# A new front: modulation per channel from transposed weights, and keys of the halo tiles summed as it arrives

### Which function is being tuned?

```python
mod = c @ w_ada + b_ada                          # c: (4, 1024), w_ada: (1024, 3072)
shift, scale, gate = jnp.split(mod, 3, axis=-1)
h = rms_norm(x, norm_g) * (1.0 + scale[:, None, :]) + shift[:, None, :]
proj = h @ w_in                                  # q 512, k 512, v 512, u 512, z 1024
# q and k: RMS norm per head of 64; attention over the own chunk of 64 and 8 chunks before it
a_out = chunk_attention(q, k, v, rel_bias)
p_out = multiscale_pool(u, w_pool, pool_scale)   # trailing means over 2, 4, 8, 16, minus the token
y = jnp.concatenate([a_out, p_out], axis=-1) * jax.nn.silu(z)
x = x + gate[:, None, :] * (y @ w_out)
```

### What does the change do?

The scale and shift parts of `w_ada` come to the chip transposed, so that a channel is a row: DVE multiplies each 128x1024 block by c laid out on all partitions and sums along the row, which leaves the modulation as one column per block of 128 channels. The halo tiles are loaded first, scaled by their own 1/rms in ACT, transposed in PE in f32, and kept with channels on partitions. As each block of 128 channels has its scale and shift, DVE applies them to that block of all four halo tiles at once, and PE adds that block into the keys of all four. For the own tiles PE spreads the columns to rows again, by a ones matrix times a diagonal one. The gate's loads are issued behind the first z weights, its sums move to the end of step 6 and to step 7, and the two matmuls that finish it move down inside step 7. `NMOD` is 16, `NHALO` is 4, `NSTG` is 8.

Queue of the DMA issues of SyncE:

```diff
-            def stage_free(n):
-                m = n - NSTG
-                if m < 0:
-                    return
-                part, kc = m // 8, m % 8
-                if kc in BY_DVE:
-                    sp.wait_ge(S["acc_added"], 3 * part + BY_DVE.index(kc) + 1)
-                elif kc == 7:
-                    sp.wait_ge(S["modsum"], 2 * part + 2)
-                else:
-                    sp.wait_ge(S["chunk_mm"], 4 * part + BY_PE.index(kc) + 1)
-
             def staged(n, src):
-                stage_free(n)
+                if n >= NSTG:
+                    sp.wait_ge(S["mod_sum"], n - NSTG + 1)
                 sp.dma_start(out=stage[n % NSTG], in_=src).then_inc(S["stage_in%d" % (n % NSTG)], 16)
 
+            def load_mod(n):
+                r = (D if n % 2 == 0 else 0) + (n // 2) * 128
+                staged(n, w_modT[r:r + 128, :])
...
             def load_x(j):
-                if j >= XR:
-                    sp.wait_ge(S["h_set"], j - XR + 1)
+                if XR <= j < XR + NHALO:
+                    sp.wait_ge(S["xhat_turned"], j - XR + 1)
+                elif j >= XR:
...
-            sp.dma_start(out=c8[:], in_=c8_d).then_inc(S["c8_in"], 16)
-            for n in range(2):
-                staged(n, w_ada[n * 128:(n + 1) * 128, D:2 * D])
-            sp.wait_ge(S["sums_zero"], 2)
...
-            for n in range(2, 8):
-                staged(n, w_ada[n * 128:(n + 1) * 128, D:2 * D])
-            sp.dma_start(out=ident[:], in_=ident_d).then_inc(S["consts_in"], 16)
...
-            load_x(0)
-            load_x(1)
-            for n in range(8, 16):
-                staged(n, w_ada[(n - 8) * 128:(n - 7) * 128, 0:D])
-            load_x(2)
-            sp.wait_ge(S["k_in0"], 16)
-            load_x(3)
+            sp.dma_start(out=cols[:], in_=cols_d).then_inc(S["cols_in"], 16)
+            sp.dma_start(out=c_row[0:1, :], in_=c_d).then_inc(S["crow_in"], 16)
+            for j in range(NHALO):
+                load_x(j)
+                if j == 0:
+                    sp.dma_start(out=ident[:], in_=ident_d).then_inc(S["consts_in"], 16)
+            for n in range(12):
+                load_mod(n)
+            load_x(4)
+            for n in range(12, NMOD):
+                load_mod(n)
...
             sp.wait_ge(S["v_in0"], 16)
-            load_x(4)
-            sp.wait_ge(S["chunk_mm"], 7)
+            load_x(5)
+            sp.wait_ge(S["mod_sum"], 14)
             for g in range(4):
-                staged(16 + g, w_uT[g * 128:(g + 1) * 128, :])
-            load_x(5)
+                staged(NMOD + g, w_uT[g * 128:(g + 1) * 128, :])
             load_x(6)
-            sp.wait_ge(S["modsum"], 4)
+            sp.wait_ge(S["q_in0"], 16)
+            sp.wait_ge(S["rows_mm"], 1)
             sp.wait_ge(S["x_sq"], 4)
             sp.dma_start(out=biasT[:].rearrange("p a b -> p (a b)"), in_=biasT_d).then_inc(S["bias_in"], 16)
...
             load_x(7)
-            for m in range(4):
+            load_x(8)
+            sp.wait_ge(S["z_in1"], 16)
+            sp.wait_ge(S["halo_hT"], 8)
+            for m in range(8):
                 load_gate(m)
-            sp.wait_ge(S["ng_set"], 1)
-            sp.wait_ge(S["z_in0"], 16)
-            for m in range(4, 8):
-                load_gate(m)
-            load_x(8)
             load_x(9)
             for kc in range(8):
```

TensorE:

```diff
-            def chunk(part, kc):
-                pe.wait_ge(S["stage_in%d" % kc], 16 * (part + 1))
-                for i in range(2):
-                    m = pe.matmul(bank[2 * part + i][:, :], lhsT=cb[:, BY_PE.index(kc), :], rhs=stage[kc][:, i * 512:(i + 1) * 512], start=(kc == 0), stop=(kc == 7))
+            def turn_xhat(j):
+                pe.wait_ge(S["xhat_set"], j + 1)
+                if j >= 2:
+                    pe.wait_ge(S["xhT_set"], j - 1)
+                for kc in range(8):
+                    t = pe.transpose(out=bank[2 * (j % 2) + kc // 4][:, (kc % 4) * 128:(kc % 4 + 1) * 128], in_=xt[j][:, kc * 128:(kc + 1) * 128], identity=identf[:])
+                t.then_inc(S["xhat_turned"], 1)
+
+            def halo_keys(kc):
+                pe.wait_ge(S["halo_hT"], kc + 1)
+                weights(0, 1, kc)
+                for j in range(NHALO):
+                    m = pe.matmul(bank[k_bank(j)][:, :], lhsT=lhs(j, kc), rhs=Wb[:, 1, kc, :], start=(kc == 0), stop=(kc == 7))
                     if kc == 7:
-                        m.then_inc(S["modsum"], 1)
-                if kc < 7:
-                    m.then_inc(S["chunk_mm"], 1)
-
-            def added(part):
-                pe.wait_ge(S["acc_added"], 3 * part + 3)
-                for i in range(2):
-                    pe.matmul(bank[2 * part + i][:, :], lhsT=ones[:], rhs=acc[:, part * D + i * 512:part * D + (i + 1) * 512], start=False, stop=False)
-
-
-            pe.wait_ge(S["cb_set"], 5)
-            chunk(0, 0)
-            pe.wait_ge(S["rows_in"], 16 * 4)
+                        m.then_inc(S["k_mm"], 1)
+                        held[k_bank(j)] = ("kn_set", j + 1)
+
+            def mod_rows(kc):
+                pe.wait_ge(S["diag_set"], 2 * kc + 2)
+                cs = slice((kc % 4) * 128, (kc % 4 + 1) * 128)
+                pe.matmul(O[:, kc // 4, cs], lhsT=ones[:], rhs=diag[:, 2 * kc, :], start=True, stop=True)
+                m = pe.matmul(S_[:, kc // 4, cs], lhsT=ones[:], rhs=diag[:, 2 * kc + 1, :], start=True, stop=True)
+                if kc == 7:
+                    m.then_inc(S["rows_mm"], 1)
+
+            def halo_value(j):
+                if j == 0:
+                    pe.wait_ge(S["gs_set"], 1)
+                elif j >= 2:
+                    pe.wait_ge(S["v_halo"], j - 1)
+                for kc in range(8):
+                    weights(j, 2, kc)
+                    m = pe.matmul(O[:, j % 2, :], lhsT=lhs(j, kc), rhs=Wb[:, 2, kc, :], start=(kc == 0), stop=(kc == 7))
+                m.then_inc(S["v_mm"], 1)
+
+            def key(j):
+                pe.wait_ge(S["hT_set"], no(j))
+                proj(j, 1, k_bank(j), "k_mm", "kn_set", j + 1)
+
+            pe.wait_ge(S["crow_in"], 16)
             pe.wait_ge(S["ones_set"], 1)
             for i in range(2):
-                pe.matmul(O[:, i, :], lhsT=ones[0:1, :], rhs=ng_row[0:1, i * 512:(i + 1) * 512], start=True, stop=True).then_inc(S["ng_mm"], 1)
-            for part in range(2):
-                if part == 1:
-                    chunk(1, 0)
-                chunk(part, 2)
...
-                added(part)
-                chunk(part, 6)
-                chunk(part, 7)
-                for i in range(2):
-                    held[2 * part + i] = (("gs_set", "shift_set")[part], i + 1)
-
...
-            def key(j):
-                pe.wait_ge(S["hT_set"], j + 1)
-                proj(j, 1, k_bank(j), "k_mm", "kn_set", j + 1)
-
-            def value(j):
-                proj(j, 2, at("v", j), "v_mm", "v_halo", j + 1)
-
-            turn_h(0, h_bank(0))
-            turn_h(1, h_bank(1))
-            key(0)
-            turn_h(2, h_bank(2))
-            key(1)
-            key(2)
+                pe.matmul(O[:, i, :], lhsT=ones[0:1, :], rhs=c_row[0:1, i * 512:(i + 1) * 512], start=True, stop=True).then_inc(S["c_mm"], 1)
+            pe.wait_ge(S["identf_set"], 1)
+            for j in range(NHALO):
+                turn_xhat(j)
+            pe.wait_ge(S["c_set"], 1)
+            for kc in range(8):
+                halo_keys(kc)
+                mod_rows(kc)
+            turn_h(NHALO, h_bank(NHALO))
+            halo_value(0)
+            halo_value(1)
             turn_k(0)
-            value(0)
+            halo_value(2)
             turn_k(1)
-            value(1)
-            turn_h(3, h_bank(3))
-            key(3)
+            halo_value(3)
             turn_k(2)
-            value(2)
-            turn_h(4, h_bank(4))
-            value(3)
```

ScalarE:

```diff
+            def scale_xhat(j):
+                act.wait_ge(S["x_rstd"], j + 1)
+                act.activation(out=xt[j][:], in_=xt[j][:], func=AF.Copy, scale=rstd[:, j:j + 1]).then_inc(S["xhat_set"], 1)
+
+            def copy_xhT(j):
+                act.wait_ge(S["xhat_turned"], j + 1)
+                act.activation(out=xhT[:, :, j * 128:(j + 1) * 128], in_=turns[:, 2 * (j % 2):2 * (j % 2) + 2, :].rearrange("p a (k t) -> p (a k) t", t=128), func=AF.Copy).then_inc(S["xhT_set"], 1)
+
             stats(0)
             stats(1)
+            scale_xhat(0)
+            act.wait_ge(S["c_mm"], 2)
+            act.activation(out=c_all[:], in_=O_flat, func=AF.Copy).then_inc(S["c_set"], 1)
             stats(2)
...
+            scale_xhat(1)
+            stats(3)
+            copy_xhT(0)
+            scale_xhat(2)
+            copy_xhT(1)
+            scale_xhat(3)
+            copy_xhT(2)
+            copy_xhT(3)
...
+            act.wait_ge(S["rows_mm"], 1)
+            act.activation(out=shift_row[:], in_=S_flat, func=AF.Copy).then_inc(S["shift_set"], 1)
             square_k(0)
-            copy_hT(2)
```

(180 more changed lines are left out.)

177 lines of the change are left out of this document (75 added, 102 removed).

### What does the profiler show before the change?

One profiled execution on the slowest core, in us unless ns is written; L12 is line 12 of the kernel. 1 busy time (PEld: TensorE's weight loads), 2 busy tenths in 40 slices (PEclk: granted clock), 3 DMA queues, 4 the chain that ended last, 5 costly groups with the idle time before them and its releaser, 6 DMA issues.

```text
span 666.9 us, 17597 instructions; the slowest of 8 cores (660.5 to 666.9 us)
## 1 busy us (share of the span) xinstructions
PE 620.4 (93%) x5980; PEld 349.8 (52%) x5980; DVE 469.2 (70%) x624; ACT 368.2 (55%) x666; POOL 223.9 (34%) x263
## 2 busy tenths in 40 slices
PE   5776989887899999999999999999999999999996
PEld 2232745553455455555555555555555555555553
DVE  4365347687566777777777777777777777777774
ACT  0224676575255655555556666655555555665562
POOL 3024354174433333333333333333333333333210
PEclk9799998998999999999999999999999999999999
DMA  8999995252644454555444544454444454334342
GB/s 235 312 182 293 224 261 201 84 203 86 184 128 127 105 154 91 133 120 166 114 130 115 137 134 135 119 145 127 134 129 134 132 131 135 103 98 104 104 120 95
DMA packets 94622, 97.81 MB, mean 147 GB/s; under 512 B 74820, under 2 KB 75332, under 8 KB 94408
## 3 DMA queue, kind: packets, MB, share of 16 engines
q1 hardware_dynamic: 88632, 75.18, 42.3%
q0 software_dynamic: 5904, 21.50, 11.2%
HBM read 67.69 MB, written 16.78 MB: 127 GB/s over the span
## 4 chain that ended last, share of the span: by engine, by line
PE 66%; DVE 10%; issue 9%; DMA 6%; ACT 4%; POOL 3%; DVEq 1%; ACTq 0%; SPq 0%; POOLq 0%
PE bank L486 25%; PE bank L639 16%; PE bank L502 6%; PE Sc L493 5%; PE O L613 5%; PE Sc L585 3%; DVE sb_shared L1209 2%; DMA sb_shared<-w_ada 2%; PE bank L585 2%; POOL sb_rq L1443 2%; DMA sb_xt<-xh 2%; ACT sb_shared L996 1%; DMA sb_Wb<-w_in 1%; PE bank L685 1%; DVE sb_xt L1146 1%
## 5 line engine op out<-in xcount | busy, mean ns | idle before, releaser
L486 PE MATMUL bank<-sb_Wb,sb_hT 128*128 128x512 bf16 x1152 | 272.9, 381 | 9.8 <-DVE sb_shared L1195 3.1
L486 PEld LDWEIGHTS bank<-sb_Wb,sb_hT 128*128 128x128 bf16 x1152 | 106.4, 98 | 127.7 <-issue 15.7
L1021 ACT ACTIVATE sb_shared<-sb_shared 128x1024 bf16<-128x1024 f32 x96 | 102.6, 1069 | 71.6 <-DVE sb_shared L1209 71.2
L639 PE MATMUL bank<-sb_Wob,sb_late 128*128 128x512 bf16 x496 | 112.9, 379 | 2.0 <-DVE sb_qkn L1181 1.4
L1443 POOL TENSOR_TENSOR sb_rq<-sb_ssq,sb_mhalf 128x8 f32<-128x8 f32 x32 | 58.2, 1818 | 166.7 <-DVE sb_ssq L1158 166.7
L1195 DVE SCALAR_TENSOR_TENSOR sb_shared<-sb_shared,bank 128x512 f32<-128x512 f32 x64 | 44.0, 688 | 52.1 <-ACT sb_shared L996 52.1
L639 PEld LDWEIGHTS bank<-sb_Wob,sb_late 128*128 128x128 bf16 x496 | 46.0, 97 | 56.0 <-issue 3.7
L1449 POOL TENSOR_TENSOR sb_rq<-sb_ssq,sb_mhalf 128x8 f32<-128x8 f32 x36 | 61.5, 1709 | 24.2 <-DVE sb_ssq L1164 24.1
L1236 DVE TENSOR_TENSOR sb_xr<-bank,sb_xr 128x512 f32<-128x512 f32 x64 | 44.2, 691 | 29.3 <-PE bank L639 26.4
L1018 ACT ACTIVATE sb_shared<-Sc,sb_bcol 128x256 bf16<-128x256 f32 x152 | 59.5, 480 | 7.3 <-PE Sc L585 6.2
L502 PEld LDWEIGHTS bank<-sb_hT,sb_Wb 128*128 128x128 bf16 x1024 | 59.4, 98 | 6.2
(11 more groups left out here) (101 smaller groups left out, 768.5 us busy)
## 6 DMA issues: line engine op xcount, KB each, us to landing
sb_xt<-xo SPq DMA_DIRECT2D x32, 512.0 KB, 4.9
sb_xr<-xo SPq DMA_DIRECT2D x32, 512.0 KB, 5.1
out<-sb_xr POOLq DMA_DIRECT2D x31, 512.0 KB, 5.7
sb_shared<-w_ada SPq DMA_DIRECT2D x17, 512.0 KB, 12.9
sb_Wb<-w_in POOLq DMA_DIRECT2D x10, 512.0 KB, 15.6
sb_xt<-xh SPq DMA_DIRECT2D x4, 512.0 KB, 11.6
sb_shared<-w_uT SPq DMA_DIRECT2D x4, 512.0 KB, 7.7
sb_Wob<-w_ada SPq DMA_DIRECT2D x4, 512.0 KB, 35.8
```

Source lines behind the costliest of these rows:

```text
L486: m = pe.matmul(bank[b][:, :], lhsT=hT[j % 3][:, kc, :], rhs=Wb[:, n, kc, :], start=(kc == 0), stop=(kc == 7))
L639: m = pe.matmul(bank[b][:, :], lhsT=yT[j % NYT][:, kc * 128:(kc + 1) * 128], rhs=Wob[:, kc, n * 512:(n + 1) * 512], start=(kc == 0), stop= ...
L1021: act.activation(out=p_of(j, u), in_=sbb[(biased(j, u) - 1) % 2], func=AF.Exp).then_inc(S["p_set"], 1)
```

### What were the times without the change?

| what | value |
|---|---|
| time, median of 3 runs | 669.76 us (667.06 to 675.76) |
| the profiled execution, span of its slowest core | 666.9 us (all cores 660.5 to 666.9) |
| PE busy | 620.4 us, 93% |
| DVE busy | 469.2 us, 70% |
| ACT busy | 368.2 us, 55% |
| POOL busy | 223.9 us, 34% |
| PE busy, 200 to 300 us | 97.86 of 100 us |
| DMA, 110 to 120 us | 0.05 of its time, 20 GB/s |

### Faster or slower?

New time over old: 1.0167, so slower.

The changed kernel takes 680.32 us (median of 4 runs, 679.49 to 683.38), the kernel before 672.76 us (median of 4, 667.06 to 676.21) beside it. The ratio is 1.0167, with a 95% interval of 1.0121 to 1.0214: slower, by some 11 us. A ratio leaves disturbed runs out on both sides, so it can differ by up to 0.6% from the quotient of two medians. The profiled execution has a span of 678.6 us on its slowest core, core 1 (all cores 675.0 to 678.6).

The account below looks back on a forecast made before the run. The front was taken as bound by loads, then by dependent steps, and PE from about 200 us. First scores 5 us earlier, 1 us lost to gate sums, 1 us regained: 669.8 - 5, about 664.5 us, range 656 to 671.

Parts of the forecast that it names:

- Five gate sums of 1.28 us now fall into step 7; I take 1 us off.: Step 7, where DVE is nearly full: three more gate sums than before, w_out loads following them, take 1 us off the gain.
- The gate's 4 MB no longer compete with the z weights, so these should not be what stops step 5.: Step 5: with the gate's 4 MB out of their way, the z weights should not stop it; no separate time given.
- the 1 us that fewer waits in steps 5 and 6 were to give back: Steps 5 and 6: fewer waits return 1 us, against the 1 us taken off for the gate sums in step 7.
- The front's own 5 us: Front, up to the first scores: they start near 83 us, 5 us earlier than the 87.94 us before.
- The last modulation block: Front loads: about 1.5 MB more ahead of this block, some 5 us, puts it at 50 us instead of 44.
- PE's work from there to the first scores: Front, after 52 us: nine projections 17 us, fold 7.9 us, turns 2 to 3 us; 28 us, plus 3 us of waits.
- The way to the other side that the prediction named: Steps 5 to 8: q and z weights issued late, gate, fold and w_out too late, PE stands still; 675 us, no own chance.
- the f32 matmuls taken from PE pay nothing where it waits for loads: Front: 23.3 us of f32 matmuls leave PE, but ran while PE waited for loads, so they pay nothing by themselves.
- PE stays the limit from 200 us on: From about 200 us on: PE bounds the kernel, and an earlier attention start moves this rest forward by as much.

### Why was the prediction wrong?

**The main cause.** The change is slower because its gate is finished too late in step 7. That part alone, put into the old kernel with its old front, takes 680.04 us against 668.36 (ratio 1.0145); with the gate's sums and the matmuls that finish it put back in the changed kernel, it takes 670.38 us instead of 680.32. The second cause is the load of tile 7, issued at 78.28 us instead of 59.84: issued early, it gives 5.3 us back (674.97 us). With both put right the kernel takes 668.84 us, ratio 0.9993 to the kernel before.

**"Five gate sums of 1.28 us now fall into step 7; I take 1 us off."** This is the step that failed: the price of finishing the gate a step later, of which the prediction names the sums only. It was put at 1 us and came out ten times as large, with step 7 grown from 22.27 to 32.97 us; the sums alone are some 4 us of it. VectorE was 9.59 us busy in 130 to 140 us before the change, so there was no room for three more sums. PE's idle time in the step rose from 2.3 to 10.0 us, by 7.7 us; the other 3 us are PE itself, whose granted clock fell to 0.78 and 0.71 in 140 to 160 us behind the stall of 4.87 us, from 1.00 before: the four f32 matmuls of the gate took 3.60 us instead of 1.10 and 1.12.

**Moving the matmuls that finish the gate down inside step 7 was not priced at all**; they are short, 2.2 us together. But an order is not a cost. In VectorE's queue the fold of the gate stands ahead of the last bias addition, and with the end of the gate late it waited 7.21 us, where before it waited 1.86. With the sums alone put back the kernel took 675.60 us, with the end back too 670.38; so, put back in this order, the place gives some 5 us and the sums the other 4 to 5.

**"The gate's 4 MB no longer compete with the z weights, so these should not be what stops step 5."** True of the z weights, and beside the point: what stopped step 5 was tile 7, whose load the change puts behind the wait for the q weights and the bias. The diff shows both waits, and the prediction read the queue only for weights. ScalarE stood 7.29 us on a tile that is needed two steps later, because its squares come ahead of the softmax in its order; PE then stood 4.89 us. So the 1 us that fewer waits in steps 5 and 6 were to give back did not come: step 5 lost 5 us, and step 6 gave 0.4.

**The front's own 5 us** did not come either. The last modulation block was forecast at 50 us instead of 44; its sum ended at 47.9 (in the kernel before, PE's last product of the modulation ended at 41.3) and the rows were there at 52.5 us, where 52 were in the sum. PE's work from there to the first scores was put at 28 us with 3 us of waits. It was 27.6 us of work, with the first 16 value matmuls at 5.30 us (granted clock 0.84 in 50 to 60 us) where two projections at 1.89 us each take 3.8, and 6.2 us of waits, 3.05 of them for the shift and scale of the first own tile, which now come as one chain behind the last block. So the waits were the term too small on this side, and the first scores came at 86.31 us and not at 83. The 87.94 us that they were compared with is the latest of the eight cores of the kernel before: the eight have their first scores at 83.98 to 87.94 us, with a median of 86.1. With the new front the medians of the six kernels lie between 84.8 and 87.1 us, with the old front and the late gate it is 86.1 again. An earlier start is not seen.

What the new front does give lies much later, and the prediction has no term for it. From the convolution of tile 8, which closes the projections of step 9, to the end of the program the six kernels with the new front take 467.9 to 468.2 us at the median of their cores, the two with the old front 470.5 and 470.6; some 1.7 us of this lie behind the convolution of the last tile. Its cause is open. With six of the gate sums in step 6, two in step 7 and tile 7 early, the kernel took 666.34 us, 0.5% less than before, though at the convolution of tile 8 it is 0.9 us behind the kernel before (194.7 against 193.8 us at the median).

**The way to the other side that the prediction named** came near with 675 us, and it has the gate and its fold arrive too late; but its cause, weights issued late, is another. The z weights and w_out had no part in it: PE's longest wait in step 7 was for VectorE, and 9.7 us by the ratio come with the old front too, where the gate's loads are early.

**Right:** that the f32 matmuls taken from PE pay nothing where it waits for loads (the new front's keys waited 14.4 us there), and that PE stays the limit from 200 us on: it is busy 396.9 us of 400 against 396.5.

### What carries over to other kernels?

Work that is moved later in a start-up sequence lands where the engines are already full, and its price is read from the busy time of that step, not from its own duration: three more sums of 1.3 us and the matmuls that finish the gate, 2.2 us together, cost 10 us when they came later. Before moving the end of a chain, look in every engine's queue at what stands behind the instruction that waits for it. And when a queue of loads gets a new wait, check each load behind it, also those whose data is wanted only steps later, for an engine that takes them in order ahead of urgent work. A lead or a lag is read over all cores: here one core against another showed 1.6 us where the medians of eight showed none.

### What did the runs show of the hardware?

One of the gate sums in step 7 took 3.33 us where the others take 1.27 to 1.28. It did so on all eight cores of the changed kernel, and also in the old front with the gate late (3.331 us). Its inputs and its output all lie in SBUF. The three sums of core 5 that read `xr` (shortest, median and longest, in ns), and GpSimd's timeline beside it on core 1:

```profile
L1266 DVE SCALAR_TENSOR_TENSOR sb_gate<-sb_xr,sb_cols,sb_gate x3: 1271/1276/3331, 139.5 to 145.3; 128x1024 f32<-128x1024 f32 x3
```

```profile
141.12 2.34 POOL L1446 TENSOR_TENSOR sb_hb<-sb_xt,sb_shift 128x1024 bf16<-128x1024 f32 x1
143.54 1.08 POOL L1439 TENSOR_SCALAR sb_rstd<-sb_ss 128x1 f32<-128x1 f32 x1
```

The sum began just as GpSimd's addition did, and ended at 144.5 us, about one undisturbed sum behind the end of that addition at 143.46. The addition kept its length (2.36 us in the kernel before), and GpSimd's next instruction, 0.22 us long in the kernel before, took 1.08. With six sums in step 6 one of them took 2.63 us: it began at 116.08 us, 0.8 us behind such an addition at 115.27, and GpSimd's next instruction took 1.08 us again. The Trainium skill, "SBUF — State Buffer", section "Who interferes with whom", says that "A DVE instruction with two SBUF inputs contends with a GpSimd instruction that reads SBUF". Of DVE's modes with two ports the same section of the Trainium skill says that whoever issues first gets the shared pair for the whole instruction, and the other is blocked. The trace agrees with the first, and looks like the second for this pair too: some 2 us of the 3.33 are a wait. So the sums moved into step 7 met GpSimd's work for the next tile, and one of them cost 2.6 times its own length.

The granted clock of PE was 1.00 in 110 to 140 us of the changed kernel and 0.78 and 0.71 in the two stretches that hold and follow its stall of 4.87 us. In step 7 PE was busy 22.9 us instead of 20.0 with the same matmuls: of the 10.7 us that the step grew, some 3 are slower matmuls and the rest is idle time. That the stall brought the clock down is read from this order of events and was not tested by itself.
